# Eighteen small loads on another queue, and another order of steps on ScalarE and VectorE, in the hybrid mixer of a long network

## The edit

The 18 small loads of the mixer move from SyncE's queue, where they stood behind the first four weight units, to ScalarE's, where they stand behind ScalarE's part of the normalisation. ScalarE's attention step copies the turned weights of head s - 1 first and then makes the exponentials of head s; before, it was the other way round. VectorE's steps of the recurrence from the second on stand behind the low part of unit n + 2 and of the projection n; before, they stood ahead of both.

```diff
@@ -1886,17 +1886,7 @@
 
 
 def mixer_sync(k):
-    se, d, u0 = k.se, k.d, k.unit_at["mixer"]
-    for u in range(u0, u0 + SLOTS):
-        load_unit(k, u)
-    se.wait_ge(*k.at("gates set", 0))
-    se.dma_start(k.bf[:, :], d["fox_bf_2"].rearrange("a h -> h a")).then_inc(*k.up("load mixer", "all", 16))
-    se.dma_start(k.sinks[:, :], d["sinks_2"][0].partition_broadcast(P)).then_inc(*k.up("load mixer", "all", 16))
-    for n, w in enumerate(("lru_wa_2", "lru_wx_2")):
-        for blk in range(LRU // LB):
-            q = blk % (P // LB) * LB
-            se.dma_start(k.gates[q:q + LB, n, blk * LB // P, q:q + LB], d[w][0, blk]).then_inc(*k.up("load gates", "all", 16))
-    for u in range(u0 + SLOTS, k.unit_at["moe"]):
+    for u in range(k.unit_at["mixer"], k.unit_at["moe"]):
         load_unit(k, u)
 
 
@@ -2057,8 +2047,15 @@
 
 
 def mixer_scalar(k):
-    ae, u0 = k.ae, k.unit_at["mixer"]
+    ae, d, u0 = k.ae, k.d, k.unit_at["mixer"]
     norm_scalar(k, "mixer", lambda n: k.mod[:, n:n + 1])
+    ae.wait_ge(*k.at("gates set", 0))
+    ae.dma_start(k.bf[:, :], d["fox_bf_2"].rearrange("a h -> h a")).then_inc(*k.up("load mixer", "all", 16))
+    ae.dma_start(k.sinks[:, :], d["sinks_2"][0].partition_broadcast(P)).then_inc(*k.up("load mixer", "all", 16))
+    for n, w in enumerate(("lru_wa_2", "lru_wx_2")):
+        for blk in range(LRU // LB):
+            q = blk % (P // LB) * LB
+            ae.dma_start(k.gates[q:q + LB, n, blk * LB // P, q:q + LB], d[w][0, blk]).then_inc(*k.up("load gates", "all", 16))
     steps = lru_scalar(k)
     for n, j in enumerate(MIXER_ORDER):
         if j in QK_TILES:
@@ -2102,16 +2099,16 @@
 
 def mixer_step_scalar(k, s):
     ae = k.ae
-    if s < len(HEADS):
-        rows, banks, _ = rows_of(k, s)
-        sink = k.sinks[:, swa_head(s):swa_head(s) + 1] if HEADS[s][0] == "swa" else None
-        rows.weights_scalar(("mix", s), s % 2, banks, 1.0, sink=sink, before=("mix", s - 2) if s >= 2 else None, before_banks=len(rows_of(k, s - 2)[2]) if s >= 2 else 0)
     if 1 <= s <= len(HEADS):
         rows, _, turns = rows_of(k, s - 1)
         if s >= 2:
             ae.wait_ge(*k.at("PV", ("mix", s - 2)))
         for b in range(len(turns)):
             rows.turned_scalar(("mix", s - 1), s - 1, b, turns[b])
+    if s < len(HEADS):
+        rows, banks, _ = rows_of(k, s)
+        sink = k.sinks[:, swa_head(s):swa_head(s) + 1] if HEADS[s][0] == "swa" else None
+        rows.weights_scalar(("mix", s), s % 2, banks, 1.0, sink=sink, before=("mix", s - 2) if s >= 2 else None, before_banks=len(rows_of(k, s - 2)[2]) if s >= 2 else 0)
     if s >= 2 and s % 2:
         pair = (s - 2) // 2
         kind, i, _ = HEADS[s - 2]
@@ -2251,8 +2248,6 @@
         ve.memset(k.neg_slope[:, h:h + 1], -2.0 ** (-8.0 * (h + 1) / SWA_HEADS)).then_inc(*k.up("slopes", h))
     steps = lru_vector(k)
     for n, j in enumerate(MIXER_ORDER):
-        if n >= 2:
-            next(steps, None)
         split_vector(k, u0 + n + 2)
         if j == N_TILES:
             ve.wait_ge(*k.at("unit", u0 + n))
@@ -2262,7 +2257,7 @@
             scale, t = HEAD_DIM ** -0.5 if j < K_A or Q_C <= j < K_C else 1.0, QK_TILES.index(j)
             ve.wait_ge(*k.at("qk hi", n))
             ve.scalar_tensor_tensor(k.qk_lo[:, t, :], k.bank[n % 2][:, :], scale, k.qk_hi[:, t, :].bitcast(F32), ALU.mult, ALU.subtract).then_inc(*k.up("qk lo", n))
-        if n == 1:
+        if n >= 1:
             next(steps, None)
         if n == FIRST_STEP - 1:
             for t in range(3):
```

## What the kernel has to compute

```python
def hybrid_mixer(h, w_in, w_out, out_gain, sinks, conv_w, conv_b,
                 lru_wa, lru_ba, lru_wx, lru_bx, lru_lam, fox_bf):
    proj = jnp.einsum('bsd,de->bse', h, w_in)
    q_a, k_a, v_a, x_b, g_b, q_c, k_c, v_c, f_c = jnp.split(proj, IN_SPLITS, axis=-1)
    y_a = sliding_window_sink_attention(q_a, k_a, v_a, sinks)      # 8 heads of 64, 2 of keys
    x_conv = causal_depthwise_conv_2(x_b, conv_w, conv_b)          # 4 taps, 256 channels
    y_b = rg_lru(x_conv, lru_wa, lru_ba, lru_wx, lru_bx, lru_lam) * jax.nn.gelu(g_b)
    log_f = jax.nn.log_sigmoid(f_c.astype(F32) + fox_bf.astype(F32))
    y_c = forgetting_attention(q_c, k_c, v_c, log_f)               # 4 heads of 64, full causal
    y = jnp.concatenate([rms_normalize(y_a), rms_normalize(y_b), rms_normalize(y_c)], axis=-1)
    return jnp.einsum('bse,ed->bsd', (y * out_gain).astype(h.dtype), w_out)
```

## Where the time went without the edit

| | before |
|---|---|
| time, median of 3 | 2936.96 us (2935.39 to 2941.61) |
| the profiled execution: its time, its span | 2941.61 us, 2940.4 us |
| mean granted clock of TensorE | 0.958 |
| TensorE matmul busy | 2748.1 us, 93% of the span |
| VectorE, ScalarE, GpSimd busy | 1623.2, 727.8, 792.8 us |
| hybrid mixer | about 2297 to 2610 us of the span |
| 2297 to 2330 us: TensorE busy, clock | 29.06 of 33.00 us, 0.64 |
| 2430 to 2460 us: TensorE busy, clock | 30.00 of 30.00 us, 0.94 |
| 2520 to 2550 us: TensorE busy, clock | 23.44 of 30.00 us, 0.77 |
| 18 small loads (bf, sinks, gates) | issued by SyncE about 2299 to 2307 us |

### One profiled run, no edit

One profiled execution on the slowest core, in us unless ns is written; L12 is line 12 of the kernel. 1 busy time (PEld: TensorE's weight loads), 2 busy tenths in 40 slices (PEclk: granted clock), 3 DMA queues, 4 the chain that ended last, 5 costly groups with the idle time before them and its releaser, 6 DMA issues. The chain is left out here.

```text
span 2940.4 us, 32784 instructions
## 1 busy us (share of the span) xinstructions
PE 2748.1 (93%) x12795; PEld 2217.2 (75%) x12795; DVE 1623.2 (55%) x2319; ACT 727.8 (25%) x1336; POOL 792.8 (27%) x804
## 2 busy tenths in 40 slices
PE   6998999999999999999999699899999999968994
PEld 5887887777778888888888589788888777656763
DVE  4433468888744343565455356454455554456766
ACT  2100125555411001110011155321010243422323
POOL 1111121211112211221211178422112124233543
PEclk9999999999999999999999899999999897879997
DMA  4434432222133333344343300044353451048995
GB/s 131 147 104 122 135 94 72 65 65 72 51 87 98 96 93 101 93 144 143 109 145 112 112 1 1 23 134 144 108 150 115 61 63 29 25 150 322 382 394 228
DMA packets 467811, 347.21 MB, mean 118 GB/s; under 512 B 34429, under 2 KB 416202, under 8 KB 467402
## 3 DMA queue, kind: packets, MB, share of 16 engines
q1 hardware_dynamic: 429208, 270.12, 31.6%
q10 hardware_dynamic: 36146, 66.61, 6.5%
q0 software_dynamic: 2304, 8.39, 0.8%
HBM read 314.66 MB, written 30.41 MB: 117 GB/s over the span
## 5 line engine op out<-in xcount | busy, mean ns | idle before, releaser
L225 POOL TENSOR_SCALAR w_hi<-w_lo_exact 128x1024 fp32r<-128x1024 f32 x369 | 411.1, 1114 | 1764.7 <-DMA w_lo_exact<-in_ffn_w_gate 401.6
L240 PE MATMUL bank<-h_hi,w_hi 128*128 128x512 f32 x1992 | 790.5, 397 | 30.3 <-DVE w_lo L232 10.7
L241 PE MATMUL bank<-h_lo,w_hi 128*128 128x512 f32 x1992 | 779.5, 391 | 0.0
L242 PE MATMUL bank<-h_hi,w_lo 128*128 128x512 f32 x1992 | 779.0, 391 | 0.0
L232 DVE TENSOR_TENSOR w_lo<-w_lo_exact,w_hi 128x1024 fp32r<-128x1024 f32 x369 | 454.4, 1233 | 156.4 <-POOL w_hi L225 155.5
L240 PEld LDWEIGHTS bank<-h_hi,w_hi 128*128 128x128 f32 x1992 | 376.5, 189 | 118.5 <-issue 24.9
L242 PEld LDWEIGHTS bank<-h_hi,w_lo 128*128 128x128 f32 x1992 | 376.3, 189 | 79.9
L241 PEld LDWEIGHTS bank<-h_lo,w_hi 128*128 128x128 f32 x1992 | 376.7, 189 | 78.6 <-issue 2.6
L242 PE MATMUL bank<-g_hi,w_lo 128*128 128x512 f32 x704 | 280.8, 399 | 0.0
L241 PE MATMUL bank<-g_lo,w_hi 128*128 128x512 f32 x704 | 277.5, 394 | 0.0
L240 PE MATMUL bank<-g_hi,w_hi 128*128 128x512 f32 x704 | 276.1, 392 | 0.0
(11 more groups left out here) (458 smaller groups left out, 3734.9 us busy)
## 6 DMA issues: line engine op xcount, KB each, us to landing
w_lo_exact<-in_ffn_w_gate SPq DMA_DIRECT2D x88, 512.0 KB, 3.8
w_lo_exact<-in_ffn_w_up SPq DMA_DIRECT2D x88, 512.0 KB, 3.9
w_lo_exact<-in_ssm_w_in SPq DMA_DIRECT2D x48, 512.0 KB, 3.9
mod_w<-in_w_mod ACTq DMA_DIRECT2D x48, 512.0 KB, 3.8
e_lo_exact<-in_w_gate SPq DMA_DIRECT2D x92, 256.0 KB, 6.5
e_lo_exact<-in_w_up SPq DMA_DIRECT2D x92, 256.0 KB, 7.8
e_lo_exact<-in_w_down SPq DMA_DIRECT2D x46, 512.0 KB, 8.1
w_lo_exact<-in_ffn_w_down SPq DMA_DIRECT2D x32, 512.0 KB, 3.9
```

The lines of the kernel that those rows point to most:

```text
L225: ge.tensor_scalar(k.w_hi[:, u % SLOTS, :], k.raw[:, u % SLOTS, :], 1.0, 0.0, ALU.mult, ALU.add).then_inc(*k.up("w hi", u))
L240: te.matmul(k.bank[bank][:, :], hi, x_hi, start=first, stop=False)
L241: te.matmul(k.bank[bank][:, :], hi, x_lo, start=False, stop=False)
L242: return te.matmul(k.bank[bank][:, :], lo, x_hi, start=False, stop=stop)
```

## Measured

Change in run time: +0.52%.

The changed kernel takes 2954.92 us (median of 4 runs, 2950.63 to 2956.2), the kernel before 2938.84 (4 runs, 2935.39 to 2941.61): the ratio is 1.0052, with a 95% interval of 1.0035 to 1.007. It is slower by some 15 us by the ratio, 16 by the medians.

The account below looks back on a forecast made before the run. TensorE was taken to bound the mixer, so only its delays count. Terms of 6 (stalls), 4 (last head) and 0 to 1 us (loads) made about 10, less 1 for the clock: 2946 us, between 2938 and 2954.

Parts of the forecast that it names:

- The direction: Whole kernel: slower at a chance of 0.72, the same 0.21, faster 0.07.
- the main cause: ScalarE's attention step: exponentials behind the copies of the turned weights stall TensorE, 6 us plus 4 us for the last head.
- the loads: ScalarE before its first copy: some 7 us of issuing against 4.90 us idle, costing 0 to 1 us.
- VectorE's order: VectorE in the mixer: two low parts come earlier, which hardly anything waits for; 0 us.
- five stalls: Steps 7 to 11: scores wait for exponentials, 1.5 us each, shorter for the full heads; about 6 us.
- the last head: End of the attention steps: exponentials, sums and GpSimd's 4.58 us exposed behind the turning and its last copy; 4 us.
- 1 us off for the clock: Mixer: granted clock is 0.71, and idle gaps may give some time back; 1 us taken off.

## Review

### Why the prediction was wrong

The prediction gave 2946 us, between 2938 and 2954; the kernel took 2954.92, against 2938.84 before. The direction was right and so was the main cause; the size missed, because the loads and VectorE's order, set at 0 to 1 us together, were not free, and because the clock took time where it was reckoned to give some back. A cost "by the ratio" below is the ratio's excess times the time of the kernel before. A weight unit is a block of weights of 128 x 1024, its high part the rounded weights and its low part, made by VectorE, what the rounding left; "step 7 to 13" are the attention steps that follow one another with no projection between.

**The main cause: ScalarE makes the exponentials of a head behind the copies of the head before.** With this order alone, of the three parts of the change, the kernel took 2947.20 us against 2938.02 (ratio 1.0034, 1.0022 to 1.0046; +10.0 us by the ratio, 9.2 by the medians), and with everything but this part 2943.18 against 2935.49 (1.0030). It is the only one of the three parts whose removal from the whole change brings the ratio down, from 1.0052 to 1.0030; with VectorE's old order it is 1.0072, and with the loads made harmless, ahead of the normalisation, 1.0058. It acts only where attention steps follow one another with no projection between: applied only to steps 0 to 6, which have projections between them, it took 2937.07 us, a ratio of 1.0000. From step 7 on TensorE wants the score bank as soon as it has turned the weights, and waits there five times for exponentials, 7.3 us in all (longest 1.8).

**The sum of that term was near, its make-up was not.** The prediction had put it at 6 us for five stalls, 4 us for the last head and 1 us off for the clock: 9 in all. The stalls came to 7.3 us. The last head came to 2 us at most: in steps 7 to 13 of the trace with this part alone, TensorE's waits for anything but exponentials are 5.7 us (3.2 for the logarithm of a norm, 1.7 for GpSimd's division, 0.8 for a low part), where they were 3.5 before, and the idle time as a whole grew by 7.8 us, hardly more than the five stalls. And the 1 us off was an addition: the busy time of the same 255 matmuls grew by 2.3 us with this part alone (71.4 against 69.1) and by 7.2 us in the whole change (76.3), at granted clocks of 0.66 and 0.60, where it was 0.67 before. Idle time grew by 6.2 us in the whole change. The four kernels with the new order in steps 7 to 13 have, one trace each, 71.4 to 76.5 us of busy time in this stretch and clocks of 0.60 to 0.66; the six with the old order there 66.2 to 69.2 us and 0.67 to 0.72. That the gaps lower the clock is not shown. Within each group the clock does not follow the idle time: of the four, the trace with the most idle time, 11.3 us, has the highest clock, 0.66, and of the six the one with the least, 3.5 us, has the lowest, 0.67; and before the change the clock was 0.50 from 2480 to 2500 us while TensorE was busy for all 20.00 us:

```profile
2480.00:2500.00 20.00, 20.00 (x61) 14.23 (x61) 5.52 (x12) 3.38 (x11) 6.52 (x7) 0.50 0.00 0
```

The Trainium skill says, in "TensorE: Matmul & The Clock Gate", Part 1, of this clock that "the default state is throttled, and activity releases the throttle"; the fall to 0.61 behind a wait of 4.51 us (next paragraph) agrees with it, and those 20 us at 0.50 without a gap don't.

**The step that failed: 18 small loads issued by ScalarE at 0 to 1 us.** The prediction reckoned some 7 us of issuing on ScalarE against 4.90 us in which it was idle, and took its first copy as needed only one projection later. Moved alone, the 18 loads cost 8.8 us by the ratio (2947.45 against 2938.02, ratio 1.0030; 9.4 by the medians). The 7 us was too low already by the trace of the kernel before, in which SyncE issued the 18 loads from 2297.60 to 2307.44, 9.8 us, 2.03 of them for one:

```profile
2297.98 2.03 SPq L1894 DMA_DIRECT2D sinks<-in_sinks  x1
2300.05 3.68 SPq L1898 DMA_DIRECT2D gates<-in_lru_wa  x8
```

On ScalarE, while weight units were being loaded, issuing them took 13.4 us in the kernel with this part alone and 14.3 us in the whole change, where the last eight took 8.96 us, single ones up to 2.93. And the copy was the smaller part of the harm. The next thing on ScalarE is the softplus of the forget gate (a small function of 4 x 512 values); VectorE waits 8.10 us for it, and on VectorE the low part of weight unit 4 stands behind that chain. With the loads moved alone, TensorE waited 2.28 us for the copy and 4.51 for the unit, and in the 5 us behind that had a clock of 0.61. Of the 9.1 us by which the mixer's stretch up to step 7 grew in that trace, 5.8 are idle time and 3.3 busy time. With the same loads on the same queue but ahead of the normalisation, where ScalarE waits for TensorE anyway, the kernel took 2936.93 us, a ratio of 1.0002: the loss is ScalarE's time at that place. The Trainium skill says in "DMA: Bandwidth & Descriptors", Issuing engines are not separate DMA queues, that starting transfers from several engines saves only the sequencer's time of starting them; these runs agree, and show the other side, that the time is then another sequencer's, which here had work that others wait for.

**The second term at 0: VectorE's recurrence steps behind the low parts.** The prediction looked only at the low parts that come earlier, and not at the recurrence that comes later. Its two convolutions (a 4-tap filter whose result TensorE needs) now stand behind low parts for whose high part or load VectorE has to wait, and TensorE waits 9.4 us for them in two places (4.9 and 4.5; 7.3 in the whole change). Alone this came to 2941.41 us, a ratio of 1.0010 that may still be nothing (0.9999 to 1.0020), since a wait of 4.7 us ahead of the first scores, for a bias that VectorE makes behind the next unit's low part, vanished in exchange. What the times do show is the sum: with ScalarE's order of copies and exponentials put back, the loads and VectorE's order together cost 7.7 us by the medians (8.8 by the ratio of 1.0030), where the prediction had 0 to 1. Beside late loads the new order of VectorE seems to help: without it the changed kernel took 2957.26 us (1.0072, 1.0058 to 1.0086) instead of 2954.92 (1.0052, 1.0035 to 1.0070). The intervals overlap, so this rests on the traces, where a wait of 6.4 us for the low part of unit 4 is there without it and gone with it.

**How the 16 us are made up.** The parts alone sum to 10.0 + 8.8 + 2.9 = 21.7 us by their ratios; the whole is 15.3 by its ratio, with an interval from 10.3 to 20.6, so the times alone do not prove that the parts overlap. The traces show where they do. Up to step 7 the mixer is 7.5 us longer in the whole change (163.8 against 156.3), while the three parts alone add 9.1, 0.9 and 3.6 us there. In steps 7 to 13 it is the other way round: 13.4 us longer, where ScalarE's order alone adds 10.1, and the surplus is busy time at the lower clock of 0.60. The mixer in the traces of before and after began 6.1 us apart, ahead of any changed instruction, and what follows step 13 differs by 3.2 us, so one pair of traces does not add up to the difference of the medians. Two things stay open. One is why the clock was 0.60 in the whole change and 0.66 with ScalarE's order alone. The other is the last few microseconds: with the loads out of the way the changed kernel still took 2954.32 us, while its trace is 3.5 us shorter up to step 7; the intervals are too wide to tell whether these were lost again elsewhere.

### What to carry to other kernels

Before an issue of transfers is moved to a compute engine's queue, look at what that engine does next and who waits for it, two hops on, and price the issue at that time of the kernel, not by the idle queue: in the kernel before, 18 loads cost nothing ahead of the normalisation and 8.8 us behind it. In a chain of steps that share banks, the operation that frees a bank for TensorE comes ahead of the one that only has to be ready a step later; filler work between the steps hides the wrong order (ratio 1.0000 with projections between), and the loss appears where the filler ends. Two reorderings that act on one queue can't be priced one by one: in the traces VectorE's order made the stretch up to step 7 3.6 us longer alone and 3.3 us shorter beside the late loads and ScalarE's new order.

### What the hardware showed that I had not expected

- The issue of one small load (4 KB) on ScalarE's queue took 0.44 us as a median for the first eight, but up to 2.93 us for one of the last eight, with weight units in flight; SyncE had needed 3.68 us for eight, ahead of them, and ScalarE about as much (3.78 and 3.75) when it issued them at that earlier time.
- The same 255 matmuls of steps 7 to 13 were busy for 66.2 to 76.5 us in ten traces, at granted clocks from 0.72 down to 0.60. That is a spread of 10.3 us, where TensorE's idle time in the stretch spreads by 7.8 (3.5 to 11.3).
- With the loads moved alone, TensorE had a granted clock of 0.71 in the 5 us that held most of its wait of 4.51 us, and of 0.61 in the next 5 us, though it was busy for all of these.
